# One expert layer in two passes: the up rows of the early tokens are gathered beside the mixers of the late tokens, every down row behind them

### What does this kernel compute?

```python
# h = x + mixers(rmsnorm(x)); y = rmsnorm(h + peer(rmsnorm(h)))
    proj = jnp.einsum('bld,de->ble', xn, w_in)
    qkv_a, gate_a, b_a, a_a, q_b, k_b, v_b, gate_b, sel_a, sel_b = split_cols(proj, IN_SIZES)
    qkv_a, conv_new = causal_conv(qkv_a, conv_buf, conv_w)
    q_a, k_a, v_a = split_cols(qkv_a, (QA, QA, VA))
    q_a = l2norm(q_a.reshape(B, L, H_A, DK_A)) * (DK_A ** -0.5)
    k_a = l2norm(k_a.reshape(B, L, H_A, DK_A))
    v_a = v_a.reshape(B, L, H_A, DV_A)
    beta = jax.nn.sigmoid(b_a.astype(f32))
    logd = -jnp.exp(a_log.astype(f32)) * jax.nn.softplus(a_a.astype(f32) + dt_bias.astype(f32))
    o_a, s_delta_new = gated_delta(q_a, k_a, v_a, beta, logd, s_delta)
    o_a = rmsnorm(o_a, gn_a) * jax.nn.silu(gate_a.reshape(B, L, H_A, DV_A).astype(f32))
    o_a = o_a.reshape(B, L, VA).astype(xn.dtype)
    q_b = rope(q_b.reshape(B, L, H_B, DK_B).astype(f32), pos)
    k_b = rope(k_b.reshape(B, L, H_B, DK_B).astype(f32), pos) * (DK_B ** -0.5)
    v_b = v_b.reshape(B, L, H_B, DV_B)
    o_b, s_ret_new = retention(q_b, k_b, v_b, s_ret)
    o_b = rmsnorm(o_b, gn_b) * jax.nn.silu(gate_b.reshape(B, L, H_B, DV_B).astype(f32))
    o_b = o_b.reshape(B, L, VB).astype(xn.dtype)
    merged = (jax.nn.sigmoid(sel_a) * jnp.einsum('blv,vd->bld', o_a, w_br_a)
              + jax.nn.sigmoid(sel_b) * jnp.einsum('blv,vd->bld', o_b, w_br_b))
    return jnp.einsum('bld,de->ble', merged, w_out), conv_new, s_delta_new, s_ret_new

def peer(h, w_q, keys, u_tab, v_tab):
    """Product-key expert retrieval. h (T, D_MODEL) -> (T, D_MODEL)."""
    T = h.shape[0]
    nblk = -(-T // PEER_BLOCK)
    hp = jnp.pad(h, ((0, nblk * PEER_BLOCK - T), (0, 0))).reshape(nblk, PEER_BLOCK, D_MODEL)
    n_cand = PEER_TOPK * PEER_TOPK

    def block(xb):
        q = jnp.einsum('td,de->te', xb, w_q).reshape(PEER_BLOCK, PEER_HEADS, 2, PEER_DQ // 2)
        s = jnp.einsum('thpd,hpkd->thpk', q, keys).astype(jnp.float32)
        s_top, i_top = lax.top_k(s, PEER_TOPK)
        cand = (s_top[:, :, 0, :, None] + s_top[:, :, 1, None, :]).reshape(PEER_BLOCK, PEER_HEADS, n_cand)
        cand_idx = (i_top[:, :, 0, :, None] * N_KEYS + i_top[:, :, 1, None, :]).reshape(PEER_BLOCK, PEER_HEADS, n_cand)
        best, sel = lax.top_k(cand, PEER_TOPK)
        eidx = jnp.take_along_axis(cand_idx, sel, axis=-1)
        gate = jax.nn.softmax(best, axis=-1)
        act = jax.nn.gelu(jnp.einsum('td,thkd->thk', xb, u_tab[eidx]).astype(jnp.float32), approximate=False)
        coef = (gate * act).astype(xb.dtype)
        return jnp.einsum('thk,thkd->td', coef, v_tab[eidx])

    return lax.map(block, hp).reshape(nblk * PEER_BLOCK, D_MODEL)[:T]
```

### What was edited?

The tokens are cut into an early group (tiles 0 and 1, 256 tokens) and a late group (tiles 2 and 3 and the 8 samples). The first norm and the big projections of `w_in`, with all the side tiles, are still done for all tokens in the first pass, and what the late group needs of them is kept. The first pass takes the early group through mixers, output projection, norm and queries. A second pass takes the late group through the same stages, and in each of these stages every engine's program carries a fixed number of gather steps (`STEPS_BESIDE`, 248 in all with the 16 of the early queries), spread over the stage by fractions of its loop. A step is one U gather, its product on VectorE and a quarter of the retrieval of a later unit when one falls due; with `V_HALFWAY = 0` no V gather is among them. The last phase, `finish`, holds the other 272 U and all 520 V gathers, with about 1.9 V gathers to each U gather from step 256 on. The old `experts` stage is split into `queries`, the class `Experts` and `finish`; `branches` and `w_out` are written anew as unrolled stages for one group. Weights that both passes need are loaded and split twice.

The diff, cut to its core:

```diff
-HALF = T // 2
+FIRST = 2 * P
+SPLIT = (slice(0, FIRST), slice(FIRST, T))
...
+STEPS_BESIDE = {"open": 16, "conv": 22, "delta": 50, "delta_s": 22, "gate_a": 7, "rotate": 9, "ret": 9, "ret_s": 22,
+                "gate_b": 11, "branches": 24, "w_out": 16, "norm2": 8, "queries": 32}
...
+EARLY, LATE = Group(0, 1), Group(2, 3, 4)
...
+def staggered(rows, beside, *stages):
+    last = len(rows) + len(stages) - 1
+    for s in range(last):
         for n, stage in enumerate(stages):
+            if 0 <= s - n < len(rows):
+                stage(s - n, rows[s - n])
+        beside((s + 1) / last)
...
+class NoSide:
...
+def delta_prompt(k, a, o, g, pre, k_tok, v_tok, beta, logd, S, bg=Idle()):
...
-    NCH = 4
+    NCH = g.chunks
...
+        side = NoSide() if g.samples else Side(k, "dp", ctx)
+        STEPS = LEVELS * NCH
...
+                        bg.dve(dve, 0.2 + 0.6 * n / STEPS)
...
+class Experts:
...
+    HELD = 2 * PH
     START, LAG = 3 * TOPK, 3 * TOPK // 2
+    HALFWAY, V_HALFWAY = 2 * HK, 0
+    SAMPLES_AT = 24
+    LATER = 3
+    STEPS = SLOTS + LAG
+    BEHIND = {"pool": 0, "dve": 5, "act": 5, "pe": 5}
...
+    def wanted(self, n):
+        if n < self.START:
+            return 0
+        if n < self.HALFWAY:
+            return (n + 1 - self.START) * self.V_HALFWAY // (self.HALFWAY - self.START)
+        if n < self.SLOTS:
+            left = self.SLOTS - self.LAG - self.V_HALFWAY
+            return self.V_HALFWAY + (n + 1 - self.HALFWAY) * left // (self.SLOTS - self.HALFWAY)
+        return n + 1 - self.LAG
+    def allot(self, steps):
+        self.start, self.end = self.end, self.end + steps
+        return self
+    def until(self, engine, part):
+        stop = min(self.STEPS, max(0, self.start + int((self.end - self.start) * part) - self.BEHIND[engine]))
+        first, self.done[engine] = self.done[engine], max(self.done[engine], stop)
+        return range(first, self.done[engine])
...
+    def pool(self, pool, part=1.0):
+        for n in self.until("pool", part):
+            u, i = divmod(n, TOPK)
+            if n < self.SLOTS:
+                if i == 0 and u < self.SAMPLE:
+                    pool.wait_ge(self.idx_ready, self.place[u] + 1)
+                if i == 0 and u == self.SAMPLE:
+                    pool.wait_ge(self.sample_in, 32)
+                wait(pool, self.dotted, n - RING + 1)
+                pool.indirect_dma_start(self.u_row[:, n % RING, :], None, self.a["peer_u"][0],
+                                        bass.IndirectOffsetOnAxis(ap=self.index_of(n), axis=0)).then_inc(self.u_loaded[n % RING], 16)
+            for m in self.downs[n]:
+                wait(pool, self.v_done, m - RING + 1)
+                pool.indirect_dma_start(self.v_row[:, m % RING, :], None, self.a["peer_v"][0],
+                                        bass.IndirectOffsetOnAxis(ap=self.index_of(m), axis=0)).then_inc(self.v_loaded[m % RING], 16)
...
+    def pe(self, pe, part=1.0):
+        for n in self.until("pe", part):
+            for m in self.downs[n]:
+                t = m // HK
+                r = ROWS[t]
+                if m % HK == 0 and t >= 3:
+                    pe.wait_ge(self.summed, t - 1)
+                pe.wait_ge(self.v_loaded[m % RING], 16 * (m // RING + 1))
+                pe.wait_ge(self.spread_done, m + 1)
+                first, last = m % HK == 0, m % HK == (HK if t < self.TILES else PER_ROW) - 1
+                for c in range(2):
+                    ins = pe.matmul(self.acc(t)[0:r, c, :], self.spread[:, m % RING, 0:r],
+                                    self.v_row[:, m % RING, c * 512:(c + 1) * 512], start=first, stop=last)
+                ins.then_inc(self.v_done, 1)
...
+    def dve(self, dve, part=1.0, also=None):
+        for n in self.until("dve", part):
+            u, i = divmod(n, TOPK)
+            if n < self.SLOTS:
+                self.dot(dve, n)
+            here = self.after.get(u, ())
+            if here and i % (4 // len(here)) == 1:
+                turn = i // (4 // len(here))
+                self.retrieve(dve, here[turn // 4], turn % 4)
+            if i == 4 + self.LATER and 1 <= u <= self.SAMPLE + 1:
+                self.weigh(dve, u - 1)
+            if n == TOPK * (self.SAMPLES_AT + 3) + 8:
+                self.sample_gates(dve)
+            if also is not None:
+                also(n)
...
+def finish(k, a, o, ex, h_store, again):
...
+        ex.allot(ex.STEPS + max(ex.BEHIND.values()) - ex.end)
...
+        def feed_forward(g, hi, lo, ex=None):
+            late, count = g.samples, len(g.rows)
+            allot = lambda name: ex.allot(STEPS_BESIDE[name]) if late else idle
             with ExitStack() as c:
+                w_raw = [k.sb(f"wq_raw{b}_{g.name}", [P, DC, P], F32, c) for b in range(2)]
+                with ExitStack() as c2:
+                    h_tok = k.sb("h_tok_" + g.name, [P, count, D], F32, c2)
+                    with ExitStack() as c3:
+                        w_out(k, a, g, hi, lo, k.sb("x_again_" + g.name, [P, count, D], F32, c3), h_tok, allot("w_out"))
+                    if late:
+                        ex.x_ffn[LATE] = k.sb("x_ffn_late", [P, count, D], side="right")
+                    else:
+                        ex = Experts(k, a)
+                    stores = [(h_store[g.at + t * P:g.at + t * P + r, :], h_tok[0:r, t, :]) for t, r in enumerate(g.rows)]
+                    loads = [(w_raw[n][:, :, :], columns(a["peer_wq"][0], n * P, P)) for n in range(2)]
+                    if not late:
+                        loads.append((ex.spare_keys(), keys_in))
+                    norm_and_turn(k, "norm2", g, h_tok, k.vecs[:, DC:2 * DC], hi, lo, stores=stores, extra=loads,
+                                  keep=(ex.x_ffn[g], a["norm_ffn"]), scratch=None if late else ex.u_row, bg=allot("norm2"))
+                queries(k, a, g, hi, lo, w_raw, keys_in, ex, ex.allot(STEPS_BESIDE["queries" if late else "open"]))
+            return ex
...
+                        convolve(k, a, o, EARLY, pre, pre_late, k_tok, v_tok)
+                        delta_prompt(k, a, o, EARLY, pre, k_tok, v_tok, beta, logd, S_delta)
+                        gate_and_turn(k, a, "gate_a", EARLY, v_tok, gate_a, a["gn_a"], DK, *oa)
...
+                        rotate(k, a, EARLY, qk_b, kb_tok)
+                        retention_prompt(k, a, o, EARLY, qk_b, v_b, kb_tok, S_ret)
+                        gate_and_turn(k, a, "gate_b", EARLY, v_b, gate_b, a["gn_b"], DV_B, *ob)
...
+                    branches(k, a, EARLY, oa, ob, side_dram[:, 2 * H:SIDE, :], y_hi, y_lo)
+            ex = feed_forward(EARLY, y_hi, y_lo)
...
+                convolve(k, a, o, LATE, pre_late, None, k_tok, v_tok, ex.allot(steps["conv"]))
+                delta_prompt(k, a, o, LATE, pre_late, k_tok, v_tok, beta, logd, S_delta, ex.allot(steps["delta"]))
+                delta_sample(k, a, o, LATE, pre_late, v_tok, beta, logd, ex.allot(steps["delta_s"]))
...
+                gate_and_turn(k, a, "gate_a", LATE, v_tok, gate_a_late, a["gn_a"], DK, *oa, bg=ex.allot(steps["gate_a"]))
...
+                    rotate(k, a, LATE, qk_b, kb_tok, ex.allot(steps["rotate"]), columns_of(0, 2 * H, LATE))
+                    retention_prompt(k, a, o, LATE, qk_b, v_late, kb_tok, S_ret,
+                                     [(S_sample[:, :, :, :].rearrange("p b h v -> p (b h) v"),
+                                       a["state_ret"][0].rearrange("b h k v -> k (b h) v"))], ex.allot(steps["ret"]))
...
+                retention_sample(k, a, o, LATE, qk_b, v_late, S_sample, ex.allot(steps["ret_s"]))
+            gate_and_turn(k, a, "gate_b", LATE, v_late, gate_b_late, a["gn_b"], DV_B, *ob, bg=ex.allot(steps["gate_b"]))
...
+                branches(k, a, LATE, oa, ob, side_dram[:, 2 * H:SIDE, :], y_hi, y_lo, ex.allot(steps["branches"]))
+                c0.close()
+                feed_forward(LATE, y_hi, y_lo, ex)
+        finish(k, a, o, ex, h_store, again)
```

More of the change, by code:

```diff
@@ L259, in _ @@
                     sp.dma_start(dst, s).then_inc(stored, 16)
-                for tiles, dst, s in stores:
-                    sp.wait_ge(summed, tiles)
+                for dst, s in stores:
                     sp.dma_start(dst, s).then_inc(stored, 16)
@@ L325, in _ @@
                     pool.wait_ge(gain_loaded, 16)
-                    for t, r in enumerate(ROWS):
+                    for t, r in enumerate(rows):
+                        bg.pool(pool, (t + 0.5) / count)
                         pool.wait_ge(scaled, t + 1)
@@ L481, in split @@
                     w_free(dve, job, result0, least, i, b)
[L482 to L501, removed]
+                    dve.tensor_tensor(wlo[b][:, :, :], raw[b][:, :, :],
+                                      whi[b][:, :, :].bitcast(F32), ALU.subtract).then_inc(w_lo_done, 1)
+                for p in plan():
+                    chunks(dve, p[0], p[1], lambda i, b: split(*p, i, b))
             @block.gpsimd
@@ L626, in take, with on_sync, on_gpsimd, quarters @@
```

(56 more changed lines are left out.)

1384 lines of the change are left out of this document (800 added, 584 removed).

### What does the profiler show before the change?

One profiled execution on the slowest core, in us unless ns is written; L12 is line 12 of the kernel. 1 busy time (PEld: TensorE's weight loads), 2 busy tenths in 40 slices (PEclk: granted clock), 3 DMA queues, 4 the chain that ended last, 5 costly groups with the idle time before them and its releaser, 6 DMA issues.

```text
span 2567.7 us, 24977 instructions
## 1 busy us (share of the span) xinstructions
PE 1953.8 (76%) x8692; PEld 1205.0 (47%) x8692; DVE 1361.5 (53%) x2783; ACT 576.6 (22%) x1167; POOL 1244.1 (48%) x1083
## 2 busy tenths in 40 slices
PE   4988698769786876968877767677777766777678
PEld 3988698559644776963322222222223222222222
DVE  2145453531556334795566666665666666666541
ACT  4223122022101324232211121211122112221121
POOL 0011110010103002367777777777777777777774
PEclk9998799679877887989999999999999999999999
DMA  3311110232131422699999999999999999999997
GB/s 105 99 50 43 45 50 13 70 113 66 46 123 56 165 99 75 212 329 381 405 370 362 384 378 390 362 365 361 373 380 360 370 356 379 379 388 367 368 409 277
DMA packets 247130, 636.91 MB, mean 248 GB/s; under 512 B 21071, under 2 KB 106383, under 8 KB 246626
## 3 DMA queue, kind: packets, MB, share of 16 engines
q0 software_dynamic: 149760, 545.33, 55.9%
q1 hardware_dynamic: 97258, 90.18, 11.1%
HBM read 617.59 MB, written 17.93 MB: 248 GB/s over the span
## 4 chain that ended last, share of the span: by engine, by line
POOL 21%; DMA 18%; PE 10%; issue 8%; DVE 3%; ACT 0%; ACTq 0%; POOLq 0%; DVEq 0%
DMA v_row<-in_peer_v,ex_eidx 17%; POOL ex_u_row L1656 11%; POOL v_row L1661 10%; PE ps L1712 8%; DVE ex_u_row L1870 1%; PE ps L535 1%; DMA ex_u_row<-in_peer_u,ex_eidx 1%; PE ps L537 1%; PE ps L536 1%; DVE ex_w_lo L1804 0%; ACT ex_w_hi L1739 0%; DVE ex_fin L1896 0%; ACT ps L1762 0%; DVE ex_hot L1853 0%; DVE ex_hot L1855 0%
## 5 line engine op out<-in xcount | busy, mean ns | idle before, releaser
L1712 PE MATMUL ps<-v_row,ex_spread 128*128 128x512 f32 (+1 forms) x2080 | 1029.6, 623 | 377.6 <-DMA v_row<-in_peer_v,ex_eidx 345.7
L1870 DVE CUSTOM_DVE_ANT_0 ex_u_row<-ex_u_row,x_ffn 128x1024 f32<-128x1024 f32 x512 | 626.3, 1227 | 515.2 <-DMA ex_u_row<-in_peer_u,ex_eidx 510.8
L1712 PEld LDWEIGHTS ps<-v_row,ex_spread 128*128 128x128 f32 (+1 forms) x2080 | 357.9, 190 | 1031.9 <-DMA v_row<-in_peer_v,ex_eidx 724.2
L1656 POOL DMA_INDIRECT ex_u_row<-in_peer_u,ex_eidx x512 | 557.2, 1088 | 212.1 <-issue 150.3
L1661 POOL DMA_INDIRECT v_row<-in_peer_v,ex_eidx x512 | 574.5, 1122 | 160.4 <-issue 100.0
L1756 ACT ACTIVATE ex_spread<-square,ret_tables 128x128 f32<-128x128 f32 (+1 forms) x520 | 184.4, 393 | 685.8 <-PE ps L1712 435.8
L1750 ACT ACTIVATE ret_tables<-ret_tables 128x16 f32<-128x16 f32 (+1 forms) x33 | 7.1, 216 | 429.9 <-DVE ret_tables L1870 429.9
L328 POOL TENSOR_TENSOR x_ffn<-norm_xn,norm_gains_row 128x1024 f32<-128x1024 f32 (+1 forms) x5 | 14.0, 2806 | 182.7 <-ACT norm_xn L283 182.7
L584 POOL TENSOR_TENSOR dp_w_lo<-dp_w_raw,dp_w_hi 128x1024 fp32r<-128x1024 f32 x8 | 19.2, 2406 | 167.3 <-ACT dp_w_hi L610 167.3
L535 PE MATMUL ps<-proj_b_whi,x_lo 128*128 128x256 f32 (+1 forms) x320 | 90.6, 283 | 10.1 <-DVE proj_b_wlo L476 10.1
L584 POOL TENSOR_TENSOR cv_w_lo<-cv_w_raw,cv_w_hi 128x1024 fp32r<-128x1024 f32 x7 | 16.9, 2426 | 153.9 <-ACT cv_w_hi L610 153.9
(11 more groups left out here) (394 smaller groups left out, 3605.6 us busy)
## 6 DMA issues: line engine op xcount, KB each, us to landing
wq_raw<-in_peer_wq SPq DMA_DIRECT2D x16, 512.0 KB, 6.6
ex_u_row<-in_peer_u,ex_eidx POOLq DMA_INDIRECT x512, 6.5
v_row<-in_peer_v,ex_eidx POOLq DMA_INDIRECT x512, 6.5
proj_a_raw<-in_w_in SPq DMA_DIRECT2D x7, 1024.0 KB, 5.0
proj_b_raw<-in_w_in SPq DMA_DIRECT2D x7, 1024.0 KB, 5.1
dp_w_raw<-in_w_in SPq DMA_DIRECT2D x8, 512.0 KB, 4.0
S_sample<-in_state_ret SPq DMA_DIRECT2D x1, 4096.0 KB
out_ret_s<-S_sample SPq DMA_DIRECT2D x4, 1024.0 KB, 4.5
```

What stands on the lines that cost most here:

```text
L1656: pool.indirect_dma_start(u_row[:, n % RING, :], None, a["peer_u"][0], bass.IndirectOffsetOnAxis(ap=index_of(n), axis=0)).then_inc(u_loade ...
L1712: ins = pe.matmul(k.pv[t % 2][0:r, c, :], spread[:, n % RING, 0:r], v_row[:, n % RING, c * 512:(c + 1) * 512], start=first, stop=last)
L1870: dve.tensor_tensor_reduce(u, u, x, 1.0, 0.0, ALU.mult, ALU.add, coef[:, n:n + 1]).then_inc(dotted, 1)
```

### What were the times without the change?

| | |
|---|---|
| time, median of 3 runs | 2570.87 us (2567.56 to 2577.89) |
| the profiled execution: its time, its span | 2569.47 us, 2567.7 us |
| busy PE / DVE / ACT / POOL | 1953.8 / 1361.5 / 576.6 / 1244.1 us |
| moved by the software DMA queue (the gathers) | 545.33 MB in 149760 packets |

### What was expected?

The prediction took the gathers to be bound by the DMA engines at 1.42 us each. It summed first pass 790, second pass 740, remaining gathers 1125 and finish 20 to 2675 us, 8 times in 10 between 2560 and 2780.

### Faster or slower?

The edit cost 4.4% of the run time.

The changed kernel takes 2681.35 us (median of 10 runs, 2670.36 to 2685.5) against 2566.63 us for the kernel before on the same chips (10 runs, 2546.65 to 2580.01): a ratio of 1.0438, 95% interval 1.0407 to 1.0469. It is slower by 4.4%. The profiled execution took 2672.14 us, its span is 2670.3 us.

The account below looks back on a forecast made before the run.

Parts of the forecast that it names:

- The cost of the split: Mixers and queries in two passes: the 733 us not done once are only partly halved, and queries no longer hide under gathers.
- the first pass at 790 us: First pass: 290 us, plus about 420 us, plus 80 us for its own queries, about 790 us.
- the second pass alone: Second pass with no slots beside it: some 520 us.
- the sample stages: Stages for the samples, all in the second pass: about 95 us.
- The price of the overlap: Second pass: 232 slots at 1.75 us add 405 us to VectorE's 260 us, bringing the pass to about 740 us.
- the waits: Second pass: waits for partners come between at least 665 us of VectorE work in order, giving about 740 us.
- POOL and the DMA have room there: Second pass: POOL and the DMA have room for the gathers moved beside it; no time was put for this.
- the DMA engines' own pace: Last phase: the 792 remaining gathers stay at the DMA's pace of 1.42 us each, 1125 us.
- 20 us to finish: End of the last phase, after the remaining gathers: about 20 us.
- its strongest way to a faster kernel: VectorE's idle time absorbs most products: second pass about 600 us, first 740 us, total 2485 us; faster by over 0.5%: chance 0.17.

### Why was the prediction right, and where two of its terms were off?

**The main cause.** The kernel is slower by 103 us between the two profiled spans (115 us between the medians) because cutting the tokens in two passes costs 250 us and the overlap of 248 U gathers gives back only 147. Both are measured: with the two passes kept and every gather and product put behind them, only the choice of the experts staying beside the second pass, the span was 2817.7 us, against 2567.7 us before and 2670.3 us with the change. Without the overlap the two passes end 356 us later than the one pass did (at 1378 us, not 1022), and the last phase, which no longer holds the queries and about half of the choice of the experts, is 106 us shorter (1439 us, not 1545).

**The cost of the split, foreseen.** The prediction put the first pass at 790 us, since the large projections and all side tiles stay in it and the queries no longer hide under gathers; it took 792 us. It put the second pass alone at 520 us; with no gathers, no products and nearly no retrieval beside it, it took 547 us. Halving the tokens doesn't halve the stages: the delta rule over the prompt, 205 us for all tokens, took 142 us for the early group, with the side tiles, and 103 us for the late group alone. Together the two passes take 1339 us, where the one pass reached its last stage at 1022 us and there did its queries mostly under gathers. That step holds (the sample stages, which the prediction counted at about 95 us, had taken 90).

**The price of the overlap, right in kind, too small.** The prediction said that the slots' VectorE work lies in the chains of the stages and brings the second pass to about 740 us: 665 us of VectorE in order, and 75 us of waits. It took 807 us, with VectorE busy 638 us and idle 169. So the work was put about right, and the waits are the term that was too small. Of the 67 us, 27 lie in the pass by itself (547 us, not 520) and 40 in what the overlap adds (260 us, not 220).

Built up by experiments, the pass takes 547 us alone; 585 us with the choice of the experts, 38 us for 103 us of added VectorE time; 663 us with the gathers and a one-column copy for each product, 78 us; 671 us with ScalarE's exponentials and GELUs, 8 us; 807 us with the products, 136 us for 251 us of VectorE. The products are the largest part, as argued. How dear a slot is follows VectorE's idle time in the stage: with all of this, gate B, whose VectorE is busy 20.6 of 22.4 us without any slot, grew by 1.9 us per slot, and the queries, with VectorE busy 21.5 of 73.2 us, by 0.7 us.

But the prediction also said that "POOL and the DMA have room there" and put nothing for the gathers themselves; with the small copies they cost 78 us. In part the weights of the stages land later: with the products left out, ScalarE waits 96 us for them with the gathers beside the pass, and 46 us with the gathers behind it. The stages with these waits grow by only 37 of the 78 us; what the other 41 us are stays open. ScalarE's table loads, 37 in the pass instead of 6, are not a large part: moving them out of the pass of the changed kernel shortened it by 10 us of 807. The steps of 8 and 10 us come from one run each, and the first pass, nearly the same in all these kernels, differs by up to 4 us between them. TensorE's clock wasn't separated either: the clock granted in the second pass is 0.73 alone and 0.66 in the changed kernel, and the same 2042 matmuls are busy 355 and 393 us.

**The last phase: the wrong limit, and a pace too slow.** The prediction took the 1.42 us per gather for the DMA engines' own pace, at a share of 0.98, and carried it over: 1125 us for the 792 gathers left, and 20 us to finish. The phase took 1071 us, 1.30 us per gather in the middle. With the 520 products taken out of the kernel before (a copy of one column in place of each), and nothing else, its gathers went from 1.42 to 1.29 us each, from 372 to 409 GB/s. So before, the products on VectorE set the pace, through the issue on POOL: 1.12 us of issue on average and 0.30 us between two issues are the whole 1.42 us, and without the products the issue takes 0.94 us. How long a U gather takes from issue to landing says the same, first in the kernel before, then with its products taken out:

```profile
DMA to landing us min/median/max: 4.5/6.5/12.3
```

```profile
DMA to landing us min/median/max: 5.0/15.2/17.8
```

Only when POOL issues faster do the gathers pile up behind one another. The timeline of the kernel before shows how a product holds up an issue (start, duration, engine; L1656 issues a U gather, L1661 a V gather, L1870 is the product):

```profile
1503.78 0.94 POOL L1656 DMA_INDIRECT ex_u_row<-in_peer_u,ex_eidx  x1 [0.31 <-issue]
1504.70 1.23 DVE L1870 CUSTOM_DVE_ANT_0 ex_u_row<-ex_u_row,x_ffn 128x1024 f32<-128x1024 f32 x1 [2.03 <-DMA ex_u_row<-in_peer_u,ex_eidx]
1505.02 1.72 POOL L1661 DMA_INDIRECT v_row<-in_peer_v,ex_eidx  x1 [0.30 <-PE ps L1712]
1505.85 0.08 DVE L1870 DVE_READ_ACCUMULATOR2_ANT ret_tables<- 128x1 f32 x1
1507.04 0.93 POOL L1656 DMA_INDIRECT ex_u_row<-in_peer_u,ex_eidx  x1 [0.30 <-issue]
1507.80 1.23 DVE L1870 CUSTOM_DVE_ANT_0 ex_u_row<-ex_u_row,x_ffn 128x1024 f32<-128x1024 f32 x1 [0.27 <-DMA ex_u_row<-in_peer_u,ex_eidx]
1508.28 1.55 POOL L1661 DMA_INDIRECT v_row<-in_peer_v,ex_eidx  x1 [0.30 <-issue]
1508.95 0.08 DVE L1870 DVE_READ_ACCUMULATOR2_ANT ret_tables<- 128x1 f32 x1
```

An issue that doesn't start inside a product takes 0.93 or 0.94 us, also when a product begins during it (1507.04). One that starts inside a product takes 1.72 or 1.55 us, and ends 0.9 us after the product has made way for the read of its sum (1505.85 and 1508.95): it first waited for the product. The stretch from 1300 to 2400 us bears this out: of its 773 issues, the 399 that start outside the products and VectorE's other instructions on two tensors take at most 0.95 us, and the 344 that start inside a product 1.20 us in the median and up to 1.98. The Trainium skill states on its page "SBUF — State Buffer", section "Who interferes with whom", that a VectorE instruction with two SBUF inputs contends with a GpSimd instruction that reads SBUF, and that the order of issue decides which of the two is blocked. The trace agrees: the issue, which reads its row numbers from SBUF, takes 1.72 us when it comes second, and 0.94 us otherwise. The same section of the Trainium skill also reports a two-input instruction that didn't stall a DMA issued from GpSimd; here one did, and the measurement decides.

Before, there was one product to two gathers; in the last phase of the changed kernel there is one to about three (249 to 729), and an issue takes 1.00 us on average instead of 1.12. With every gather behind the two passes, a phase with all the products but with less of the choice of the experts, it took 1.06 us, and a gather 1.37.

**The sum came out right by luck.** The second pass was 67 us longer than put and the last phase, with its finish, 74 us shorter (1071 us, not 1145), and 2675 us against 2681 us measured is closer than the steps deserve. The prediction named, as its strongest way to a faster kernel, a second pass of 600 us and a first of 740 us; the first stayed at 792 us, and 600 us is only 53 us above the second pass with nothing beside it.

### What carries over to other kernels?

Work that is moved beside another stage is priced by the engine that both share, not by the queue that it frees: here a last phase shorter by 368 us was bought with 222 us of a longer second pass, and with 250 us for splitting the stages to make room at all. Put such work where the shared engine is idle: a slot cost 0.7 us in the queries and 1.9 us in gate B. Before a phase is called bound by the DMA, add up the engine that issues: here 1.12 us of issue and 0.30 us between issues were the whole 1.42 us per gather, and a DMA share of 0.98 hid that the same queue reaches 1.29 us once VectorE's products are out of its way. To price an overlap, measure the stage with nothing beside it and then add one engine's share at a time.

### What did the runs show of the hardware?

- An indirect gather's issue on GpSimd takes 0.94 us, and up to 1.99 us in the gather phase of the kernel before, when it starts inside a two-input VectorE instruction. In the second pass of the changed kernel, where a run of such instructions stood beside it, one took 5.44 us. The products take 1.23 us on average with the gathers beside them; two in the second pass that started while GpSimd was multiplying two tiles took 2.57 and 2.64 us.
- Gathers of 128 rows of 4 KB reach 409 GB/s on one core, flat over 1000 us with the products out. The profile's DMA share then reads 1.03 and a U gather lands 15.2 us after its issue in the median; at a share of 0.98 it landed after 6.5 us, so that share is no proof of a full queue.
- In the second pass the granted TensorE clock is 0.66 on average (0.50 in gate A and the rotation, where TensorE is busy 5 of 67 us, the lower of its two levels; 1.00 in the last phase).
